# The first modulation third is laid out and loaded in two groups of output columns, and ScalarE's tables are loaded by hand

### What is the reference?

```python
def ada_mod(cond, w, b):
    m = jax.nn.silu(cond) @ w + b                 # w: 1024 x 6144, for each layer
    return jnp.split(m[..., None, :], 6, axis=-1) # shift, scale, gate of mixer; the same of feed-forward

h = modulate(rmsnorm(x, norm_mix[layer]), sh_m, sc_m)     # h * (1 + scale) + shift
y = even_mixer(h, w_in_even[j], ...)              # p = h @ w_in: 1024 x 1536, then DFT and gMLP
x = x + g_m * y
```

### Which lines change?

The host rearranges the first third of `w_ada` so that its first four units hold the columns of shift and scale for tiles 0 to 3, over all rows, and the last four those for tiles 4 to 7. A unit is still 1 MB and four matmuls of 512 columns. The first group is taken and turned into columns alone, and the input projection starts on its tiles; units 5 to 7 of the first third and the second pick are placed between the first tiles of block 0, and the units of the second third that stood in block 0 move to its second half, two at a time. The loads are issued in a matching order. The tokens are copied out of PSUM by VectorE instead of ScalarE, the squares go to a buffer of their own, and the sums of squares start ahead of the first unit. ScalarE's function tables are loaded by hand throughout the kernel, with one table for both logarithm and exponential. The semaphore counts of the later thirds are raised by one to match.

```diff
+SILU, GELU, SQRT = "silu_and_others", "gelu_and_others", "sqrt_and_others"
+LN_EXP = "natural_log_exp_and_others"
...
+C_PART = 520
+C_RES = 524
...
+            c[32 * j + s, C_PART + 2 * (j % 2) + s] = 1.0
...
-            return ar(X_ROWS + i * NT, NT)
+            return h_slots[:, i // 2, i % 2 * NT:(i % 2 + 1) * NT]
...
+            def even_next(u):
+
+                sp.wait_ge(ada_used, 4 if u < 4 else 5)
+                even_load(u)
+
+            for a in range(4):
                 ada_load(a)
             even_load(0)
-            for a in range(6, KT):
+            for a in (4, 5):
                 ada_load(a)
             even_load(1)
-            for u in range(2, R):
-
-                sp.wait_ge(ada_used, 4 if u < 4 else 5)
-                even_load(u)
+            for a in (6, 7):
+                ada_load(a)
+            even_next(2)
+            ada_load(KT)
+            even_next(3)
+            ada_load(KT + 1)
+            even_next(4)
+            ada_load(KT + 2)
+            even_next(5)
...
+                if i > 2:
+                    ada_load(KT + i)
...
+            def first_unit(a):
+
+                half, b = a // 4, a % 4
+                pe.wait_ge(*ada_landed(a))
+                w = ada_slot(a)
+                for j in range(4):
+                    m = pe.matmul(ps[32 * j:32 * j + 32, (1, 6)[half], :], cond[:, 2 * b + j // 2, :],
+                                  w[:, j * BANK:(j + 1) * BANK], start=(b == 0), stop=(b == 3), skip_group_check=True)
+                m.then_inc(ada_used, 1)
+
+            def first_pick(half):
+
+                pe.wait_ge(ada_row, half + 1)
+                for q in range(4):
+                    m = pe.matmul(ps[:, (2, 5)[half], 4 * q:4 * q + 4], ar(ADA_ROW + q * P, P),
+                                  con[:, C_PART:C_PART + 4], start=True, stop=True)
+                m.then_inc(ada_sel, 1)
...
-            for a in range(KT):
-                ada_unit(a, 1, a == 0, a == KT - 1)
-                if a in (2, 3):
-                    first_strips(a - 2)
-                if a == 4:
-                    pe.wait_ge(part_rdy, 1)
-                    pe.matmul(ps[:, NORM_BANK[0], :], ones, ar(FIRST_INV, NT), start=True, stop=True).then_inc(sq_mm, 1)
-            ada_pick(0, 2)
-            warm(5, 3)
+            pe.wait_ge(x_out, 4)
+            first_strips(0)
+            pe.wait_ge(cond_rdy, 1)
+            first_unit(0)
+            pe.wait_ge(x_out, 8)
+            first_strips(1)
+            for a in (1, 2):
+                first_unit(a)
+            pe.wait_ge(part_rdy, 1)
+            pe.matmul(ps[:, NORM_BANK[0], :], ones, ar(FIRST_INV, NT), start=True, stop=True).then_inc(sq_mm, 1)
+            first_unit(3)
+            warm(5, 1)
+            first_pick(0)
+            warm(5, 1)
+            first_unit(4)
...
-                    m.then_inc(pe_used, 1)
+                        if kk:
+                            m.then_inc(pe_used, 1)
+                        if blk == 0 and kt == 0:
+                            first_unit(5)
+                        if blk == 0 and kt == 1:
+                            first_unit(6)
+                            first_unit(7)
+                        if blk == 0 and kt == 2:
+                            first_pick(1)
                     u += 1
 
-                    if blk == 0:
-                        ada_unit(KT + k, 7, k == 0, k == 3)
-                    else:
+                    if blk == 0 and k >= 2:
+                        for a in (2 * k - 4, 2 * k - 3):
+                            ada_unit(KT + a, 7, a == 0, a == 3)
+                    if blk == 1:
                         if k == 0:
                             pe.wait_ge(a_out, 4)
                         ada_unit(KT + 4 + k, 3, k == 0, k == 3)
...
+            def first_square(i):
+
+                act.wait_ge(x_out, i + 1)
+                act.activation(square_at(i), xT[:, i, :], ACT.Square).then_inc(sq_done, 1)
+
             def first_hi():
 
                 for kt in range(KT):
+                    if kt == 4:
+                        act.wait_ge(ada_used, KT)
+                        act.wait_ge(ada_sel, 1)
+                        act.activation(ar(ADA_ROW, BANK), ps[:, 6, :], ACT.Copy).then_inc(ada_row, 1)
                     act.wait_ge(h32_done, kt + 1)
                     act.activation(hh(kt), ar(X_ROWS + kt * NT, NT), ACT.Copy).then_inc(hhi_done, 1)
                     if kt in (1, 4, 6):
                         split_to(split[0] + 1)
 
 
+            def table(name):
+
+                act.preload_act_table_set(name)
+
+            table(SILU)
+            for i in range(4):
+                first_square(i)
             act.wait_ge(vec_out, 1)
             act.wait_ge(cond_zero, 1)
             for s in range(2):
                 m = act.activation(cond[:, :, s], vT[:, V_C + s * KT:V_C + (s + 1) * KT], ACT.Silu)
             m.then_inc(cond_rdy, 1)
-            act.wait_ge(lb_step, 1)
-            act.activation(lb[:, :], lb[:, :], ACT.Exp).then_inc(lb_step, 1)
-            for kt in range(KT):
-                act.wait_ge(x_tr, kt + 1)
-                act.activation(xT[:, kt, :], ps[:, (1 + kt) % 8, :], ACT.Copy).then_inc(x_out, 1)
-            act.wait_ge(x_out, 8)
-            act.activation(junk[:, :], eps[:, :], ACT.Ln)
-            for i in range(KT):
-                act.activation(square_at(i), xT[:, i, :], ACT.Square).then_inc(sq_done, 1)
+            for i in range(4, KT):
+                first_square(i)
+            table(LN_EXP)
             inv = ar(FIRST_INV, NT)
             act.wait_ge(sq_mm, 2)
             act.activation(inv, ps[:, PART_BANK[0], :], ACT.Copy, scale=1.0 / 32).then_inc(part_rdy, 1)
@@ -2039,10 +2095,11 @@
             act.wait_ge(var_done, 1)
             act.activation(inv, inv, ACT.Exp, scale=-0.5).then_inc(std_done, 1)
             split_to(1)
-            act.wait_ge(ada_used, KT)
-            act.activation(ar(ADA_ROW, BANK), ps[:, 1, :], ACT.Copy).then_inc(ada_row, 1)
+            act.wait_ge(lb_step, 1)
+            act.activation(lb[:, :], lb[:, :], ACT.Exp).then_inc(lb_step, 1)
             first_hi()
 
+            table(GELU)
...
-            act.activation(junk[:, :], eps[:, :], ACT.Ln)
+            table(LN_EXP)
             norm(1, NT, 0, SH_F, 2)
+            table(SILU)
...
+                        if g == 0:
+                            table(LN_EXP)
...
+                        if k == 4 or not late:
+                            table(LN_EXP)
...
-                        act.activation(junk[:, :], eps[:, :], ACT.Silu)
+                        table(SILU)
...
+            def first_cols(half):
+
+                dve.wait_ge(ada_sel, half + 1)
+                a, b = 4 * half, 4 * half + 4
+                dst = adaT[:, 0, 0:16, :].rearrange("p (t k) s -> p t k s", t=2)[:, :, a:b, :]
+                add = bias[:, 0, 0:16, :].rearrange("p (t k) s -> p t k s", t=2)[:, :, a:b, :]
+                src = ps[:, (2, 5)[half], 0:16].rearrange("p (q t s) -> p t q s", q=4, t=2)
+                for s in range(2):
+                    m = dve.tensor_tensor(dst[:, :, :, s], src[:, :, :, s], add[:, :, :, s], ALU.add)
+                if half:
+                    m.then_inc(ada_done, 1)
+                    dve.wait_ge(ada_done, 1)
+                else:
+                    link(m)
+                for s in range(2):
+                    m = dve.scalar_tensor_tensor(coef[:, a:b, s], adaT[:, 0, SC_M * KT + a:SC_M * KT + b, s], 1.0,
+                                                 vT[:, V_NMIX + a:V_NMIX + b], ALU.add, ALU.mult)
+                if half:
+                    m.then_inc(coef_rdy, 1)
+                    dve.wait_ge(coef_rdy, 1)
+                else:
+                    link(m)
+
             def first_inv(kt):
 
                 dve.tensor_tensor(ar(X_ROWS + kt * NT, NT), xT[:, kt, :], ar(FIRST_INV, NT), ALU.mult).then_inc(x_inv, 1)
@@ -2417,20 +2504,32 @@
                     dve.tensor_tensor(hl(kt), ar(X_ROWS + kt * NT, NT), hh(kt).bitcast(F32),
                                       ALU.subtract).then_inc(h_done, 1)
 
-                dve.wait_ge(coef_rdy, 1)
+                first_cols(0)
                 for kt in range(KT):
                     x = ar(X_ROWS + kt * NT, NT)
+                    if kt == 4:
+                        first_cols(1)
                     dve.wait_ge(x_inv, kt + 1)
                     for s in range(2):
                         a, b = s * N_LAT, (s + 1) * N_LAT
                         m = dve.tensor_scalar(x[:, a:b], x[:, a:b], coef[:, kt, s:s + 1],
                                               adaT[:, 0, SH_M * KT + kt, s:s + 1], ALU.mult, ALU.add)
                     m.then_inc(h32_done, 1)
-                    if kt:
+                    if kt == 0:
+                        split_to(1)
+                    if kt in (1, 2, 3, 6, 7):
                         lo_h(kt - 1)
-                    if kt < KT - 5:
```

(79 more changed lines are left out.)

### Where does the old version spend its time?

One profiled execution on the slowest core, in us unless ns is written; L12 is line 12 of the kernel. 1 busy time (PEld: TensorE's weight loads), 2 busy tenths in 40 slices (PEclk: granted clock), 3 DMA queues, 4 the chain that ended last, 5 costly groups with the idle time before them and its releaser, 6 DMA issues.

```text
span 1712.2 us, 27878 instructions
## 1 busy us (share of the span) xinstructions
PE 1644.0 (96%) x11745; PEld 1252.2 (73%) x11745; DVE 866.3 (51%) x1209; ACT 676.8 (40%) x901; POOL 49.0 (3%) x62
## 2 busy tenths in 40 slices
PE   6999999999999999999999998898999999999998
PEld 3667677888888689889866586666888767766553
DVE  2535524533633558889642465546555455654311
ACT  4333621222222655555440354444444444444101
POOL 0000000000000011211100000000000000000000
PEclk8999999999999999999999999999999999999999
DMA  9845166534533123323899999999999999999997
GB/s 386 311 149 172 62 235 230 205 92 160 193 128 99 35 89 106 99 68 99 293 341 374 381 420 420 420 421 403 404 419 420 413 413 394 421 421 421 379 420 309
DMA packets 117198, 480.44 MB, mean 281 GB/s; under 512 B 10016, under 2 KB 53200, under 8 KB 71120
## 3 DMA queue, kind: packets, MB, share of 16 engines
q1 hardware_dynamic: 116656, 478.28, 71.9%
q10 hardware_dynamic: 416, 0.36, 0.1%
HBM read 477.56 MB, written 1.05 MB: 280 GB/s over the span
## 4 chain that ended last, share of the span: by engine, by line
PE 82%; DMA 9%; DVE 5%; ACT 3%; issue 1%; SPq 0%; DVEq 0%; ACTq 0%
PE ps L931 18%; PE ps L932 17%; PE ps L933 17%; PE ps L1748 7%; PE ps L1822 4%; PE ps L1737 4%; DMA arena<-in_moe_up 2%; DMA raw<-in_moe_w 2%; PE ps L950 2%; DMA arena<-in_moe_w 2%; PE ps L1380 1%; DVE w_lo L2372 1%; DMA raw<-in_moe_up 1%; DMA a_slots<-in_moe_up 1%; PE ps L1814 1%
## 5 line engine op out<-in xcount | busy, mean ns | idle before, releaser
L2372 DVE TENSOR_TENSOR w_lo<-raw,w_hi 128x1024 fp32r<-128x1024 f32 x220 | 263.9, 1222 | 279.0 <-ACT w_hi L1962 277.1
L1962 ACT ACTIVATE w_hi<-raw 128x1024 fp32r<-128x1024 f32 x220 | 226.0, 1054 | 379.4 <-PE ps L933 292.5
L931 PE MATMUL ps<-h_hi,w_hi 128*128 128x512 f32 (+1 forms) x736 | 278.9, 379 | 3.0 <-DVE h_lo L2454 2.2
L933 PE MATMUL ps<-h_lo,w_hi 128*128 128x512 f32 (+1 forms) x736 | 273.2, 371 | 0.0
L932 PE MATMUL ps<-h_hi,w_lo 128*128 128x512 f32 (+1 forms) x736 | 272.9, 371 | 0.0
L931 PEld LDWEIGHTS ps<-h_hi,w_hi 128*128 128x128 f32 x736 | 138.6, 188 | 48.0 <-issue 21.7
L2372 DVE TENSOR_TENSOR w_lo<-arena,w_hi 128x1024 fp32r<-128x1024 f32 x106 | 125.4, 1222 | 81.5 <-ACT w_hi L1962 79.2
L933 PEld LDWEIGHTS ps<-h_lo,w_hi 128*128 128x128 f32 x736 | 138.6, 188 | 24.5
L932 PEld LDWEIGHTS ps<-h_hi,w_lo 128*128 128x128 f32 x736 | 138.8, 189 | 21.9
L931 PE MATMUL ps<-w_hi,s_parts 128*128 128x512 f32 x336 | 136.3, 406 | 10.7 <-DVE w_lo L2372 10.7
L1962 ACT ACTIVATE w_hi<-arena 128x1024 fp32r<-128x1024 f32 x106 | 106.5, 1052 | 95.3 <-DMA arena<-in_moe_w 48.9
(11 more groups left out here) (423 smaller groups left out, 2405.3 us busy)
## 6 DMA issues: line engine op xcount, KB each, us to landing
arena<-in_moe_up SPq DMA_DIRECT2D x89, 1024.0 KB, 11.6
raw<-in_moe_up SPq DMA_DIRECT2D x70, 1024.0 KB, 11.6
arena<-in_moe_w SPq DMA_DIRECT2D x48, 1024.0 KB, 15.2
a_slots<-in_moe_up SPq DMA_DIRECT2D x44, 1024.0 KB, 12.8
raw<-in_moe_w SPq DMA_DIRECT2D x38, 1024.0 KB, 14.8
arena<-in_w_ada SPq DMA_DIRECT2D x35, 1024.0 KB, 5.1
raw<-in_ffn_w SPq DMA_DIRECT2D x66, 512.0 KB, 5.9
a_slots<-in_moe_w SPq DMA_DIRECT2D x22, 1024.0 KB, 14.1
```

Source lines behind the costliest of these rows:

```text
L931: pe.matmul(dst, s_h, m_h, start=start, stop=False, **kw)
L933: return pe.matmul(dst, s_h, m_l, start=False, stop=stop, **kw)
L1962: act.activation(w_hi[:, o % R, :], src, ACT.Copy).then_inc(hi_done, 1)
L2372: dve.tensor_tensor(w_lo[:, o % R, :], src, w_hi[:, o % R, :].bitcast(F32), ALU.subtract).then_inc(lo_done, 1)
```

### How long did it take before?

| what | value |
|---|---|
| median of three runs | 1714.64 us |
| the profiled execution, its own time | 1714.13 us |
| its span in the trace | 1712.2 us |
| PE busy | 1644.0 us (96%) |
| DVE busy | 866.3 us (51%) |
| ACT busy | 676.8 us (40%) |
| PE in the first 40 us | 24.11 us busy, mean granted clock 0.87 |
| DMA share in the first 40 us, and from 900 us to 1712 us | 0.97 and 0.99 |
| w_lo of one unit on DVE (L2372, 128x1024) | 1222 ns |
| w_hi of one unit on ACT (L1962, 128x1024) | 1054 ns |

### What was predicted before the run?

The serial prologue before TensorE's input projection was taken as the bound. Block 0's 3.4 to 4 us, the norms' 2.4 and the gates' 0.5 were summed to 6.5 us, giving 1708.2 us, range 1704.5 to 1712.0.

### What happened to the run time?

Faster: a run takes 0.62% less time than it did.

The changed kernel took 1705.81 us in the median of nine runs (1701.42 to 1710.13), beside 1714.64 us for the kernel before (nine runs, 1711.25 to 1718.11). The ratio is 0.9938, with a 95% interval of 0.9922 to 0.9954: faster by 0.5 to 0.8%. The profiled execution is one of the longer ones, 1710.13 us.

The account below looks back on a forecast made before the run.

Parts of the forecast that it names:

- the start of the first product: In the prologue: the input projection starts near 31.3 us instead of 40.02, about 8.7 us earlier.
- the table loads: In later norms and the recurrence's gates: hand-loaded tables save 2.4 us and some 0.5 us.
- the time of the fourth unit: In the prologue: units begin 2 to 4 us before 20.18, partly at the lower clock; the fourth ends near 25 us.
- What block 0 gives back: Block 0: units and pick cost 4.1 us, tile 4 waits 1 to 1.5 us; net gain 3.4 to 4 us.
- three norms: Later norms: only TensorE's remaining wait, 2.7 us over three norms, can shrink; 2.4 us counted.
- the recurrence: Recurrence's gates: table loads fall away but seldom stand on the path; some 0.5 us may come.
- The strongest way to the other side: Blocks 0 and 1: VectorE's queue and late weights stall 9 us, about 1717 us; slower by over 0.2%: 0.03.

### Why was the prediction right on the side and short in size?

The forecast was 1708.2 us, 6.4 us less than before; the median of nine runs was 1705.81 us, 8.8 us less. The ratio 0.9938 (0.9922 to 0.9954) stands for 1704.0 us (1701.3 to 1706.8), below the forecast range of 1704.5 to 1712.0. The side was right; two terms were sized too small, the start of the first product and the table loads, and a loss behind them was not in the sum.

**The main cause.** By the first gather of the router the changed kernel was 11.8 us ahead (869.9 instead of 881.7 us). Some 6.4 us come from the prologue, where the first modulation third is taken in two groups, and 5.4 us from the table loads that left ScalarE's chains (5.6 us when these were tried alone). In a second set of runs, where the kernel before took 1716.83 us and the changed kernel 1709.22, the hand-loaded tables alone took 1711.92 us and were 5.0 us ahead at that gather, having been 0.6 us late in the prologue. With everything but the grouping it took 1711.59 us, was 5.0 us ahead there too, and had no lead at all after the mixer (187.1 us, before 186.7, with the change 180.3). Of that, 1.9 us is a clock that fell to 0.50 while TensorE waited 3.9 us for the first tile; so about 4.9 of the 6.4 us are shown to need the grouping, and 1.5 us might be had without it, which was not run.

**The first product, forecast 8.7 us earlier, came 11.6 us earlier.** The step that failed was the time of the fourth unit, "near 25 us" with a pick near 27, since part of the units was taken to run at the lower clock. They began at 16.4 instead of 20.18 us, within the 2 to 4 us that were forecast; their speed was wrong. Before, TensorE idled for 4.1 us at 16 us and then ran at a granted clock of 0.50 (1.2 GHz) from 20 to 24 us; with sums of squares and a unit in that gap it stayed at 1.00 (2.4 GHz), the unit was in at 22.6 us and the pick stood at 23.58. The Trainium skill, "TensorE: Matmul & The Clock Gate", Part 1, says that idleness throttles the engine to 1.2 GHz and that work releases it; the two windows agree. From the pick's end to the first product took 3.9 us, forecast 4.3.

**The clock alone would have brought little.** With eight units ahead of the first product and a full clock until 34 us, TensorE waited for the eighth unit's transfer (31.75 us) and the first product was at 38.51 us. The grouping halves what must have landed before the first tile; the early copies and the clock then let TensorE use it. The grouping without the early copies was not run.

**What block 0 gives back was right.** Forecast were 4.1 us for three units and a pick and 1 to 1.5 us of waiting at tile 4; the trace shows 5.2 us in all, 1.4 us of it a wait for the weight split at tile 4. So block 0 ended 6.5 us earlier, where 3.4 to 4 were forecast. (The forecast's own terms, 8.7 less 5.1 to 5.6 us, give 3.1 to 3.6; the slip is small beside the 2.9 us by which the first product was missed.)

**The tables were sized at 2.9 us and gave 5.6.** This is the second step that failed, and two mistakes lie in it. It took the 2.7 us that TensorE was seen waiting in three norms (1.1, 1.1 and 0.5 us) as the cap and counted 2.4 us. With the hand-loaded tables alone the three norms took 1.3, 1.3 and 1.1 us less, 3.6 us together, since the product behind each now starts ahead of the recorded end of the dummy matmuls, by 0.2 us in two of them and 0.6 us in the last; so a recorded wait is no cap. It also gave the recurrence only 0.5 us, although the norm of the last head group had two loads of 1.28 us in its chain and TensorE waited 1.17 us behind it: that norm gave 1.4 us and the start of the recurrence 0.6. The Trainium skill, "ScalarE: Activation LUTs", section "Table sets: the hidden batching unit", says that a logarithm followed by an exponential needs one load, as one set holds both; the hand-loaded kernel shows that, with no load between the two, while the automatic placement before had one there each time. The same page, section "What ACT_TABLE_LOAD costs", puts a switch at about 1283 ns plus a drain of about 1380 ns, so two switches would come to an estimated 5.3 us. The load is 1.28 us in the trace, but no drain is to be seen: at the last head norm of the kernel before the load begins 0.02 us behind the copy and the Ln begins 0.01 us behind it. The measurement decides.

**A part of the lead is lost again, and the forecast had no term for it.** In one profile of the changed kernel the granted clock fell to 0.50 in the router, behind 0.53 us of idleness, and from the first gather to the first scaling it took 19.5 instead of 15.0 us; in another it stayed at 1.00, though TensorE had been busy for the same 3.28 of 4 us ahead of it. Without the dummy matmul that stands in that gap every run took 1707.04 us or more; with two of them every run of the same set took 1706.64 us or less, and the medians were 1707.35 and 1702.9. Part of those 4.5 us may lie elsewhere: the one profile without the dummy had lost 2.2 us in the prologue already, to a clock of 0.50 from 30 to 32 us. From the first gather to the first scaling the kernel took 19.5 us without the dummy, and 14.8 and 16.6 us in the two profiles with two. The lead of 11.8 us at the gather, kept to the end, would give 1702.8 us (1714.64 less 11.8); the changed kernel's own runs reach 1700.21 and 1701.42 but their medians are 1705.81 and 1709.22. Short falls of the clock in the expert stage scatter both kernels too. That the router's fall is commoner in the changed kernel than in the others is likely and not shown. In the profiles of the kernel before, of the tables alone and of everything but the grouping the same gap of 0.53 us brought no fall, one profile each. In the second set these last two were 4.9 and 5.2 us faster than before by the median, with a lead of 5.0 us at the gather, while the changed kernel was 7.6 us faster with a lead of 11.8. Since the too small gains and the missing loss have opposite signs, the median came nearer to the forecast than the steps were; that was luck.

**The strongest way to the other side did not come.** VectorE's queue held, and the weights came in time: the changed order of loads cost no wait of TensorE's for a transfer in block 0.

### What carries over to other kernels?

Where a prologue waits for a reduction over all of a large matrix, order the matrix by what the first tiles need: half of the output columns over all rows let the first tile start after half of the transfer, here 10.1 us earlier than with all of it (28.4 against 38.5 us). Some 5.2 us of this went back to the work that moved into the stream. Look at ScalarE's chain between a sum and its use for table loads even where TensorE is kept busy by dummy matmuls: loading them by hand, with one set for logarithm and exponential, took 5.6 us off. Where times scatter through the clock, compare start times along two traces as well as the end: the lead was constant within 0.1 us up to 870 us in both profiles, and the end differed by 7.

### What did the runs show that was not expected?

- The same instructions with the same idle time led to a fall of the clock in one execution and to none in another: after 3.28 of 4 us busy, 0.58 and 0.50 or 1.00. The kernel before had the same gap of 0.53 us behind the same 3.28 of 4 us and stayed at 1.00. The Trainium skill, "TensorE: Matmul & The Clock Gate", Part 1, says that the monitor is free-running and that the same kernel therefore varies from run to run; the pair of profiles shows such a variation, though not its reason.
- A single dummy matmul more in a gap of 0.53 us, with the gather at 869.45 us instead of 869.93, was worth several us in the median: 1703.97 against 1709.22 us beside each other, though the intervals to the kernel before overlap (0.9908 to 0.9956 and 0.9935 to 0.9975).
- The profiles with the changed prologue differ by no more than 0.6 us at the second norm (179.8 to 180.4 us), except that of the kernel without the dummy, at 182.3 us: its clock had been 0.91 from 18 to 36 us, with 0.50 from 30 to 32 us, behind the wait of 1.9 us ahead of the first product, though the change to it lies in the router. The changed kernel waits the same 1.9 us there and stayed at 1.00 in both its profiles. So the prologue can lose some of its gain in an execution too.
